# Half-head weight tiles for the rotated Q and K, joined by copies, in a two-layer hybrid decoder

## The edit

Half-head tiles, an order of tiles, copies, and the diagonals' engine.

A weight tile of Q or K now holds the first halves, or the second halves, of four heads, so two tiles (A, B) give all that both rotated halves need: A cos - B sin and B cos + A sin. The exchanged copies are no longer projected: 16 weight tiles per half of a layer in place of 24, beside the four of V. VectorE reads each PSUM tile twice and writes the two rotated parts to a staging tile STG; SyncE's queue then copies them, 32 partitions at a time, to their rows of QT and KT, eight copies for each rotation. The recurrent unit's tiles move ahead of the groups of heads, two V tiles follow each group, and the convolution's tiles end a half. ScalarE builds the diagonals, eight behind each V tile of the second half. The diff leaves out names, waits for the copies in later stages, the sign of the sine table and the first half of ScalarE's reordering.

```diff
@@ -149,7 +149,7 @@
         self.order = []
         for l in range(NL):
             for h in range(2):
-                self.order += [("in", l, h, 8 + i) for i in range(16)] + [("in", l, h, i) for i in (2, 0, 3, 1, 4, 6, 5, 7)]
+                self.order += [("in", l, h, i) for i in (4, 6, 8, 9, 10, 11, 5, 7, 12, 13, 14, 15, 2, 0, 3, 1)]
...
@@ -371,21 +371,25 @@
 
 
 
-    GROUPS = [(p, tq) for p in range(4) for tq in range(2)]
+
+
+
+    GROUPS = [(g, tq) for g in range(2) for tq in range(2)]
 
     def pe_project(pe, weave, l, h):
         if l == 0 and h == 0:
             run(pe_stat_x(pe, (l, "mix_pre", 0)))
         if h == 0:
-            weave.add(pe_stat_x(pe, (l, "mix_pre", 1)), 3)
-        for i, (p, tq) in enumerate(GROUPS):
+            weave.add(pe_stat_x(pe, (l, "mix_pre", 1)), 4)
+        for i, (g, tq) in enumerate(GROUPS):
+            if tq == 0:
+                pe_tiles(pe, l, h, (("b_x", g, 4 + g), ("b_gate", g, 6 + g)))
             tb = 2 * h + tq
             for j in range(4):
-                pe_proj(pe, ("rope", l, p, tb, j // 2, j % 2), ("in", l, h, 8 + 4 * p + j), h_rhs(tb), h_events(l, "mix_pre", tb), used=tq == 1)
-            if i:
-                pe_v(pe, l, 8 * h + i - 1)
-            weave.tick()
-        pe_v(pe, l, 8 * h + 7)
+                pe_proj(pe, ("rope", l, g, tb, j // 2, j % 2), ("in", l, h, 8 + 4 * g + j), h_rhs(tb), h_events(l, "mix_pre", tb), used=tq == 1)
+            for j in range(2):
+                pe_v(pe, l, 8 * h + 2 * i + j)
+                weave.tick()
         for ch in range(2):
             for tq in range(2):
                 for name, w in (("a_gate", 2 + ch), ("a_val", ch)):
@@ -393,11 +397,12 @@
                     pe_proj(pe, (name, l, ch, tb), ("in", l, h, w), h_rhs(tb), h_events(l, "mix_pre", tb), used=tq == 1)
                     weave.tick()
         weave.finish()
-        for ch in range(2):
+
+    def pe_tiles(pe, l, h, some):
+        for name, ch, w in some:
             for tq in range(2):
-                for name, w in (("b_x", 4 + ch), ("b_gate", 6 + ch)):
-                    tb = 2 * h + tq
-                    pe_proj(pe, (name, l, ch, tb), ("in", l, h, w), h_rhs(tb), h_events(l, "mix_pre", tb), used=tq == 1)
+                tb = 2 * h + tq
+                pe_proj(pe, (name, l, ch, tb), ("in", l, h, w), h_rhs(tb), h_events(l, "mix_pre", tb), used=tq == 1)
 
     def pe_v(pe, l, blk):
 
@@ -414,8 +419,11 @@
         if l == 0 and h == 0:
             run(act_pre(act, (l, "mix_pre", 0)))
         if h == 0:
-            weave.add(act_pre(act, (l, "mix_pre", 1)), 1)
-        for blk in range(8 * h, 8 * h + 8):
+            weave.add(act_pre(act, (l, "mix_pre", 1)), 2)
+        for i in range(8):
+            if i % 4 == 0:
+                act_b(act, l, h, i // 4)
+            blk = 8 * h + i
             tile = ("v", l, blk)
             for w in bk.due("act", ("full", tile), ("ones_v", l), *([("v_out", l, blk - 2)] if blk >= 2 else [])):
                 act.wait_ge(*w)
@@ -423,10 +431,11 @@
                      in_=ps[bk.bank(tile)].rearrange("p (a c d) -> p a c d", a=4, c=2)).then_inc(
                 *bk.hit("vs", ("v_staged", l, blk), ("emptied", tile)))
             weave.tick()
+            if h:
+                act_diag(act, l, i)
         for ch in range(2):
             for tq in range(2):
...
@@ -435,19 +444,32 @@
                     *bk.hit("glu_s", ("glu_s", l, ch, tb), ("emptied", tile)))
...
+    def act_b(act, l, h, ch):
+        for tq in range(2):
+            tb = 2 * h + tq
+            tile = ("b_x", l, ch, tb)
+            for w in bk.due("act", ("full", tile), *stored(l, 0)):
+                act.wait_ge(*w)
+            act.copy(out=BX[:, ch, 4 + tb * TB:4 + (tb + 1) * TB], in_=ps[bk.bank(tile)]).then_inc(
+                *bk.hit("bx", ("bx", l, ch, tb), ("emptied", tile)))
+        for tq in range(2):
+            tb = 2 * h + tq
+            tile = ("b_gate", l, ch, tb)
+            for w in bk.due("act", ("full", tile)):
+                act.wait_ge(*w)
+            act.activation(out=BG[:, ch, tbs(tb)], in_=ps[bk.bank(tile)], func=AF.Gelu_apprx_tanh).then_inc(
+                *bk.hit("bg", ("bg", l, ch, tb), ("emptied", tile)))
+
+    def act_diag(act, l, part):
+
+        if part == 0:
+            for w in bk.due("act", ("ident", l), ("par",), ("h", l, "mix_pre", 7, 1), *stored(l, 1)):
+                act.wait_ge(*w)
+        for n in range(8 * part, min(8 * part + 8, 62)):
+            ins = act.activation(out=DGS[:, n // 31, n % 31, :], in_=IDENT, func=AF.Identity, scale=par(l, "conv_w", n))
+            if n % 31 == 30:
+                ins.then_inc(*bk.hit("diag", ("diag", l, n // 31)))
 
@@ -462,12 +484,13 @@
             run(dve_pre(dve, (l, "mix_pre", 0)))
         elif h == 0:
             weave.add(dve_post(dve, (l - 1, "ffn_post", 1), yf))
-        for i, (p, tq) in enumerate(GROUPS):
-            dve_rope(dve, l, p, 2 * h + tq, tq)
-            weave.tick()
+        for i, (g, tq) in enumerate(GROUPS):
+            for qk in range(2):
+                dve_rope(dve, l, h, g, tq, qk)
+                weave.tick()
         weave.finish()
         if h == 0:
-            for w in bk.due("dve", *stored(l, 0)):
+            for w in bk.due("dve", *stored(l, 0), *moved(l, 0)):
                 dve.wait_ge(*w)
             dve.memset(UPB[:, :, 0:32], 0.0).then_inc(*bk.hit("glu", ("upad", l)))
             dve.memset(BX[:, :, 0:4], 0.0).then_inc(*bk.hit("glu", ("bpad", l)))
@@ -482,62 +505,74 @@
         if h == 0:
             run(dve_pre(dve, (l, "mix_pre", 1)))
 
-    def dve_rope(dve, l, p, tb, slot):
-        for qk in range(2):
-            name = ("q", "k")[qk]
-            for sw in range(2):
-                tile = ("rope", l, p, tb, qk, sw)
-                for w in bk.due("dve", ("full", tile), ("csn", l, tb)):
-                    dve.wait_ge(*w)
-                dve.tensor_tensor(out=RT[:, 2 * qk + sw, :], in0=ps[bk.bank(tile)], in1=CSN[:, slot, sw, :], op=ALU.mult).then_inc(
-                    *bk.hit("rope", ("rope", l, p, tb, qk, sw), ("emptied", tile)))
-            for w in bk.due("dve", ("rope", l, p, tb, qk, 0), ("rope", l, p, tb, qk, 1)):
+    def rotation(h, g, tq, qk):
+
+        n = 4 * (2 * g + tq) // 2 + qk
+        return n, n % 4
+
+    def moved(l, h):
+        return [("moved", l, h, n) for n in range(8)]
+
+    def dve_rope(dve, l, h, g, tq, qk):
+        tb = 2 * h + tq
+        n, slot = rotation(h, g, tq, qk)
+        for i, (ab, cs) in enumerate(((0, 0), (1, 1), (0, 1), (1, 0))):
+            tile = ("rope", l, g, tb, qk, ab)
+            for w in bk.due("dve", ("full", tile), ("csn", l, tb), *([("rot", l, h, n - 1, i // 2)] if n else [])):
                 dve.wait_ge(*w)
-            dve.tensor_tensor(out=(QT, KT)[qk][:, p, tbs(tb)], in0=RT[:, 2 * qk, :], in1=RT[:, 2 * qk + 1, :], op=ALU.add).then_inc(
-                *bk.hit(name, (name, l, p, tb)))
+            dve.tensor_tensor(out=RT[:, i, :], in0=ps[bk.bank(tile)], in1=CSN[:, tq, cs, :], op=ALU.mult).then_inc(
+                *bk.hit("rope", ("rope", l, h, n, i), *([("emptied", tile)] if i >= 2 else [])))
+        for ab in range(2):
+            before = [("moved", l, h, n - 4)] if n >= 4 else [("h", l, "mix_pre", 7, 1), *stored(l, h)] if h else stored(l, h)
+            for w in bk.due("dve", ("rope", l, h, n, 2 * ab + 1), *before):
+                dve.wait_ge(*w)
+            dve.tensor_tensor(out=STG[h][:, slot, ab, :], in0=RT[:, 2 * ab, :], in1=RT[:, 2 * ab + 1, :],
+                              op=(ALU.subtract, ALU.add)[ab]).then_inc(*bk.hit("rot", ("rot", l, h, n, ab)))
 
     def pool_project(pool, l):
         if l:
             for w in bk.due("pool", ("full", ("y", l - 1, "ffn_post", 1, 7))):
                 pool.wait_ge(*w)
-        pool.dma_start(out=WV.rearrange("p k (a c) -> p k a c", a=4), in_=dr["w_in"][l, 24:28].rearrange("a p k c -> p k a c")).then_inc(
+        pool.dma_start(out=WV.rearrange("p k (a c) -> p k a c", a=4), in_=dr["w_in"][l, 16:20].rearrange("a p k c -> p k a c")).then_inc(
             *bk.hit("wv", ("wv", l), by=16))
         pool.dma_start(out=IDENT, in_=dr["ident"]).then_inc(*bk.hit("setup_pool", ("ident", l), by=16))
         for a in range(4):
             pool.dma_start(out=GW[:, a, :], in_=dr["gw"][l, a]).then_inc(*bk.hit("gw", ("gw", l), by=16))
         pool.memset(VS.rearrange("p s a c -> p (s a c)"), 1.0).then_inc(*bk.hit("ones_v", ("ones_v", l)))
-        pool_feed(pool, wts.index[("in", l, 1, 8)])
+        pool_feed(pool, wts.index[("in", l, 1, 4)])
         for w in bk.due("pool", ("sq_used", (l, "mix_pre", 1), 7, 1)):
             pool.wait_ge(*w)
         pool.dma_start(out=MSK.rearrange("p a t -> p (a t)"), in_=dr["msk"]).then_inc(*bk.hit("masks", ("masks", l), by=16))
-        for ch in range(2):
-            pool_feed(pool, wts.index[("in", l, 1, 8 + 4 * ch + 7)])
```

(65 more changed lines are left out.)

## The computation

```python
SEQ = 2048; D_MODEL = 1024; HEAD_DIM = 64; ATT_HEADS = 8; DEPTH = 2
def apply_rope(x, cos, sin):
    x1, x2 = jnp.split(x.astype(jnp.float32), 2, axis=-1)
    c = cos[None, :, None, :]
    s = sin[None, :, None, :]
    return jnp.concatenate([x1 * c - x2 * s, x2 * c + x1 * s], axis=-1).astype(x.dtype)
...
    for l in range(DEPTH):
        h = rms_norm(x, g_mix_pre[l])
        a_val, a_gate, b_x, b_gate, q, k, v = jnp.split(h @ w_in[l], IN_SPLITS, axis=-1)
        y_a = conformer_conv_mixer(a_val, a_gate, conv_w[l], conv_b[l], conv_ln_g[l], conv_ln_b[l])
        y_b = griffin_recurrent_mixer(b_x, b_gate, lru_conv_w[l], lru_conv_b[l], lru_w_a[l],
                                      lru_b_a[l], lru_w_i[l], lru_b_i[l], lru_lambda[l])
        y_c = dilated_attention_mixer(q, k, v, cos, sin)
...
```

## Where the time went without the edit

| | |
|---|---|
| time before, median of three | 2542.31 us |
| profiled execution, its time | 2529.97 us |
| its span on the slowest core | 2528.1 us |
| TensorE busy (PE) | 2282.3 us, 90% |
| VectorE busy (DVE) | 1239.3 us, 49% |
| ScalarE busy (ACT) | 1211.7 us, 48% |
| GpSimd busy (POOL) | 559.4 us, 22% |
| mean granted TensorE clock, per core | 0.968 to 0.971 of full |

### Profiler output for the unedited kernel

One profiled execution on the slowest core, in us unless ns is written; L12 is line 12 of the kernel. 1 busy time (PEld: TensorE's weight loads), 2 busy tenths in 40 slices (PEclk: granted clock), 3 DMA queues, 4 the chain that ended last, 5 costly groups with the idle time before them and its releaser, 6 DMA issues.

```text
span 2528.1 us, 34844 instructions; the slowest of 8 cores (2518.4 to 2528.1 us)
## 1 busy us (share of the span) xinstructions
PE 2282.3 (90%) x12704; PEld 1073.6 (42%) x12704; DVE 1239.3 (49%) x1271; ACT 1211.7 (48%) x1581; POOL 559.4 (22%) x696
## 2 busy tenths in 40 slices
PE   2998988898899999999999899989789999998895
PEld 0443544445334444444444344544434344443342
DVE  2443154334354971698155324433543398429932
ACT  1121687864565551445213038877555556334331
POOL 1134000011002451345111710000101044214420
PEclk8999999999999999999999999999999999999998
DMA  8445311356224565356466351116624256435633
GB/s 190 82 87 104 71 39 33 120 97 100 36 41 68 74 92 74 66 102 120 75 108 124 68 121 39 38 37 164 90 40 67 42 71 91 74 54 99 117 59 95
DMA packets 132131, 206.85 MB, mean 82 GB/s; under 512 B 52608, under 2 KB 59008, under 8 KB 131968
## 3 DMA queue, kind: packets, MB, share of 16 engines
q0 software_dynamic: 76768, 130.91, 35.7%
q1 hardware_dynamic: 55200, 73.73, 9.1%
HBM read 312.41 MB, written 23.07 MB: 133 GB/s over the span
## 4 chain that ended last, share of the span: by engine, by line
PE 65%; ACT 9%; issue 9%; DVE 9%; DMA 5%; POOL 3%; DVEq 0%; ACTq 0%; POOLq 0%
PE psum L322 28%; PE psum L1164 12%; PE psum L311 11%; POOL DGS L518 3%; DMA WS<-w_in 3%; PE psum L669 2%; PE psum L607 2%; PE psum L636 2%; PE psum L207 1%; PE psum L410 1%; PE psum L604 1%; DVE UU L1216 1%; DVE GT L1216 1%; PE psum L219 1%; DVE XA L294 1%
## 5 line engine op out<-in xcount | busy, mean ns | idle before, releaser
L322 PE MATMUL psum<-HB,WS 128*128 128x512 bf16 x1664 | 369.0, 381 | 24.9 <-DVE UU L1213 18.6
L322 PE MATMUL psum<-HA,WS 128*128 128x512 bf16 x1664 | 365.0, 379 | 3.3 <-DVE GT L1220 1.9
L1164 PE MATMUL psum<-G,WD 128*128 128x512 bf16 x1408 | 308.5, 379 | 0.0
L361 ACT ACTIVATE SQY<-psum 128x1024 bf16<-128x1024 f32 x96 | 98.3, 1024 | 368.4 <-PE psum L1164 251.1
L1257 POOL TENSOR_TENSOR G<-GT,UU 128x1024 bf16<-128x1024 f32 x88 | 219.8, 2498 | 206.0 <-ACT GT L1189 89.9
L322 PEld LDWEIGHTS psum<-HB,WS 128*128 128x128 bf16 x1664 | 162.1, 98 | 228.0 <-issue 38.1
L322 PEld LDWEIGHTS psum<-HA,WS 128*128 128x128 bf16 x1664 | 161.8, 98 | 199.2 <-issue 5.2
L1164 PEld LDWEIGHTS psum<-G,WD 128*128 128x128 bf16 x1408 | 137.8, 98 | 166.1
L492 DVE TENSOR_TENSOR RT<-psum,CSN 128x512 f32<-128x512 f32 x128 | 88.3, 691 | 227.3 <-PE psum L311 227.0
L311 PE MATMUL psum<-HA,WS 128*128 128x512 bf16 x768 | 173.8, 385 | 22.4 <-DMA WS<-w_in 19.6
L311 PE MATMUL psum<-HB,WS 128*128 128x512 bf16 x768 | 173.8, 387 | 19.9 <-DMA WS<-w_in 19.9
(11 more groups left out here) (151 smaller groups left out, 3422.0 us busy)
## 6 DMA issues: line engine op xcount, KB each, us to landing
WS<-w_up POOLq DMA_DIRECT2D x176, 256.0 KB, 4.3
WS<-w_in POOLq DMA_DIRECT2D x96, 256.0 KB, 5.2
WD<-w_dn POOLq DMA_DIRECT2D x64, 352.0 KB, 4.5
VR<-vd SPq DMA_DIRECT2D x24, 768.0 KB, 4.9
XA<-xT SPq DMA_DIRECT2D x16, 512.0 KB, 10.0
XB<-xT SPq DMA_DIRECT2D x16, 512.0 KB, 13.5
WS<-w_out POOLq DMA_DIRECT2D x32, 256.0 KB, 4.1
WS<-w_mkv POOLq DMA_DIRECT2D x32, 256.0 KB, 5.1
```

Source lines behind the costliest of these rows:

```text
L322: mm = pe.matmul(ps[b + tq], WS[:, s, kc, :], rhs(kc, tq), start=kc == 0, stop=kc == 7)
L361: act.activation(out=SQY[:, slot, :], in_=pair(bk.bank(tile)), func=AF.Square).then_inc(*bk.hit("sq", ("sq", nm, oc)))
L1164: mm = pe.matmul(ps[b + tq], WD[:, n % 3, i, :], G[:, gc, tbs(tq)], start=gc == 0, stop=gc == NGC - 1)
```

## On the chip

Faster: a run takes 4.1% less time than it did.

The changed kernel takes 2436.49 us in the median of its runs, the kernel before 2540.52 us beside it: a ratio of 0.9591, 95% interval 0.9562 to 0.9619, so 104 us or 4.1% faster. Each of the two medians holds one execution in which one die ran at a lower granted clock; the ratios and intervals, and the medians given with the experiments, leave such executions out.

A forecast was written before the change was run, and what follows sets the result against it. The prediction took TensorE to set the pace in the input projection: 2542 - 111 (matmuls) - 28 (diagonals) + 28 (waits coming back) = 2431 us, plus a few for SyncE's copies, giving 2434 us, range 2408 to 2468.

The forecast's parts named there:

- the two gains: In the input projection: 111 us from 512 fewer matmuls on TensorE, about 28 us from moving the diagonals to ScalarE.
- The matmuls, 111 us, from eight in 1.73 us: Input projection, four halves: 512 fewer TensorE matmuls at 1.73 us per eight save 111 us, all on the path.
- The diagonals, about 28 us: Projection: on ScalarE the diagonals no longer delay GpSimd's weight loads; 9.9 us idle and about 4 us lower clock per layer.
- VectorE keeps up, at 4.2 us for a rotation: Projection: VectorE's 4.2 us per rotation stays behind TensorE's 5.2 us pace, except level in layer 1's first half.
- 25 to 30 us come back at the turn to the second half: End of first half: TensorE waits 10 to 15 us per layer for VectorE's normalised rows, with ScalarE's root among the gates.
- "A few" us for SyncE's copies: SyncE's queue: its many small copies add a few us to the sum of 2431 us.
- All copies one after another, 2930 us: Projection: 8 copies for each of 32 rotations run serially at 3.2 us, 819 us replacing about 430; 3% chance.

## Afterwards

### Why the prediction was right

2434 us was forecast, 2408 to 2468, and 2436.49 us came: faster by 4.1%. The main cause is TensorE's 512 matmuls of exchanged copies that are no longer done: left out alone in the kernel before, they shorten the two projections by 93.3 us, and by 109.1 us where the diagonals have been taken from GpSimd first (128.7 for both, less 19.6 for the diagonals). The forecast put the two gains together at 139 us and what comes back at about 31; in the projections they measured 128.7 and 30.8 us. That the time was hit within 3 us is in part luck: the projections gained 97.9 us, not 108, and the traced executions differ by 92 us, the medians by 104, because the kernel before took 2529.97 us where it was traced and 2535 us or more beside the changed kernel; the forecast started from 2542 us. Point by point:

- **The matmuls, 111 us, from eight in 1.73 us.** Right in mechanism and size, once nothing else holds TensorE. Alone they bring 93 us, because the loads that stand behind GpSimd's diagonals then hold TensorE longer: 30.9 us of waiting for weights in the second halves in place of 19.9, and a granted clock of 0.94 in the projections in place of 0.97.
- **The diagonals, about 28 us.** Right as a mechanism, but the size isn't one number. Moved to ScalarE alone they bring 19.6 us of projection: 15.1 us less waiting for weights, where the forecast had all 20, and 4.6 us from a better clock, where it had 8. On top of the fewer tiles they bring 35.4 us (128.7 - 93.3), and put back on GpSimd in the changed kernel they cost 24.6 us. The forecast read the wait and the slow clock of the kernel before and took them as fixed; the wait depends on how fast TensorE asks for tiles. One of the 124 diagonals took 592 ns on GpSimd and takes 389 ns on ScalarE (medians), but what counts is that no weight load stands behind it there.
- **VectorE keeps up, at 4.2 us for a rotation.** Right: four products and two sums take 0.682 and 0.681 us each, 4.1 us, and in layer 1 VectorE waited 110 us for TensorE before its products.
- **25 to 30 us come back at the turn to the second half, where TensorE waits for VectorE's eight rows and ScalarE's root.** Right in mechanism and in sum: the changed kernel's projections are 30.8 us longer than those of the kernel before with fewer tiles and ScalarE's diagonals, 12.7 us in layer 0 and 18.1 in layer 1. TensorE idles 14.1 us for the rows and 7.1 us for the root, so 10 to 11 us per layer, the low end of the forecast; its matmuls are also busy 9.7 us longer at a lower granted clock, for which the forecast had no term. With the recurrent tiles put back behind the first half the wait for the rows is gone, yet the projections got only 12.2 us shorter: the wait for the root grew from 7.1 to 13.0 us.
- **"A few" us for SyncE's copies.** About right for the changed kernel as it is, but only because their price lies hidden beside the other waits of the turn. SyncE issues a copy in 0.59 us, eight for a rotation, so in layer 1 its queue runs 5 to 7 us for each rotation, about TensorE's own pace; the V stores, and VectorE's zeroing of the convolution's input, come behind it. The trace shows VectorE idle for 11.3 us on the last copy in layer 1. With the staging tile elsewhere, so that the zeroing waits for no copy, the projections are 2.9 us shorter and the whole time is the same, as the rows (13.9 us) and the root (6.6 us) still hold TensorE at the turn. With the recurrent tiles back, though, the root hangs on the last copy in both layers, and 18.6 us of the 30.8 remain. What both edits together would leave wasn't measured.
- **All copies one after another, 2930 us.** It did not come: a copy lands in 2.6 to 4.2 us, but the next is issued after 0.59 us.

The Trainium skill's page "DMA: Bandwidth & Descriptors" says, under "Issuing engines are not separate DMA queues", that the sequencer's time to start a DMA "is usually small relative to the DMA itself". For one copy the trace agrees: 0.59 us to issue against 2.6 to 4.2 us to land. For the queue as a whole it isn't small: with eight copies in a row the issuing, not the landing, sets the queue's pace.

What stays open: outside the two projections and the mixing the changed kernel is some 6 us longer (768.7 against 764.9 us between the first mixing and the second projection, 793.1 against 791.2 us after the second mixing). The kernels of all experiments show 767 to 770 us in the first of these stretches too; no run isolates it.

### What to carry to other kernels

An engine that issues the weight loads should compute nothing between them: 124 small operations on GpSimd cost 20 to 35 us, the more the faster TensorE ran. When tiles are reordered, look for the ones that used to stand over another engine's serial work: here the turn between two halves lost its cover, and TensorE dropped to the lower clock besides. Waits that run side by side hide one another: removing one alone showed 12.2 us of the 30.8, removing another 2.9, and what removing both would show wasn't measured. Count the issues of a DMA queue, not only its bytes: 8 copies of 32 KB cost the queue 5 to 7 us, and whatever is issued behind them waits that long.

### What the runs showed of the hardware

One issue of a 32-partition copy within on-chip memory took SyncE's queue 0.59 us in the median (0.51 to 1.84 us), as compared with 0.37 to 0.54 us for a V store of 192 KB: the issue's price does not go by the bytes. While TensorE did lone matmuls, each behind a row that takes VectorE 1.2 us, the granted clock was 0.59 in the mean over 10 us of layer 0's turn; in the 10 us before, TensorE had been busy for 5.29 us. Taking two costs away together was worth more than their sum (128.7 us against 93.3 + 19.6), because the one, the late loads, grew when the other went (30.9 us of waiting in place of 19.9).
